# PEER experts in a decoder layer: the last 32 first keys leave the gathers of U as well as V, and dense blocks of U are multiplied with all tokens

## The chip, the cores and the metric

One NeuronCore of a Trainium2 chip (trn2) runs the kernel in one launch. The metric is device time in microseconds, the median of several executions; lower is better. TensorE does matrix products and transposes, ScalarE (ACT) activations and copies, VectorE (DVE) elementwise work and reductions, GpSimd (POOL) issues the gathers, SyncE (SP) issues plain loads.

## What is computed

A decoder layer for 256 tokens of width 2048, all in float32. The first half (input projection, attention, convolution, output projection, layer norm) gives `h`; it isn't touched. The second half is a retrieval of single-neuron experts (PEER) and is what the change is about:

```python
q = (h @ w_query).reshape(B, S, 8, 2, 128)
s = einsum('bshcd,hckd->bshck', q, sub_keys)          # 128 keys per half
top_s, top_i = top_k(s, 16)
cand = top_s[..., 0, :, None] + top_s[..., 1, None, :]
best_s, best_i = top_k(cand.reshape(..., 256), 16)
eid = i1 * 128 + i2                                   # first key, second key
g = softmax(best_s)
a = gelu(einsum('td,thkd->thk', h, expert_u[eid]))
y = einsum('thk,thkd->td', g * a, expert_v[eid])
out = layernorm(ALPHA * h + y)
```

So each token picks 8 heads x 16 = 128 experts of 16384; each expert is a row of U and a row of V, 2048 floats (8 KB) each. An expert's number is 128 times its first key plus its second.

## The kernel before

The tokens lie in two tiles of 128 (t = 0, 1). A unit n = 8 t + h is one head of one tile, 16 units in all; a pick m = 16 n + k is one expert for each of the 128 tokens of the tile.

**Ids.** VectorE's `ids` (L1768) finds the 16 best experts of one unit. `first_ids` and `ids(0)` come first, the others between the dots at places listed in `IDS_AT` (L50).

**U side.** For each pick GpSimd's `gather_u` (L521) fetches 128 rows of U, one per token, by an indirect DMA into one of RU = 8 slots; a slot is free when its dot is done. VectorE's `dot` (L1821) multiplies the slot with the tokens and sums along the row. ScalarE's `unit` (L1394) makes the softmax numerators (`expo_gate`) and the gelu of the 16 dots of a unit (`gelu_unit`, which waits for those dots). VectorE's `gates_of` (L1828) makes the coefficients.

**V side, picks 0 to 143.** `gather_v` (L536) fetches 128 rows of V into one of RV = 7 slots. ScalarE's `scaled` (L1315) multiplies each row with its coefficient in place, and TensorE adds the transpose of the slot into PSUM (L996 to L1000: 16 transposes of 128x128 per pick). GpSimd works through one list: 64 U gathers first, then for each V gather m the U gathers up to 64 + 5 (m + 1) / 4.

**V side, picks 144 to 255.** VectorE's `add_row` (L1857) multiplies a slot with its coefficients and adds it to the tokens of tile 1; the last 12 picks are halved between VectorE (`add_right`) and TensorE (L1021).

**The dense experts.** First keys from 128 - FD = 88 on (FD = 40) are left out of the V gathers of units 0 to 13: the gather has a bound, `ROWS`, past which a row isn't fetched, and the coefficient is zeroed. Instead, for each of these 40 first keys the 128 rows of V are a block, loaded by SyncE with a plain 1 MB DMA into the U slots when the dots are done, and TensorE multiplies it with a 128x128 matrix of coefficients, second keys by tokens (`dense_mm`, L961: 4 matmuls of 512 columns per tile and block). To build these matrices the picks of a tile are transposed (`pick_transposes`, L939), VectorE's `hot_rows` (L1839) makes one-hot rows of first and second keys for 8 tokens (from tile 1 every second set of second keys comes from ScalarE's `key_rows`), TensorE's `dense_rows` (L948) multiplies them, and ScalarE's `dense_out` (L1371) copies the result out of PSUM. There are 16 such builds per tile; their places among the dots are `HOT0_AT` and `HOT1_AT`, among the V picks m = 93, 95, ... for tile 0 and 133, 134, ... for tile 1. The units 14 and 15 aren't part of it: their V rows are all gathered.

Every engine works through its program in the order written; between engines there are semaphores, `x.wait_ge(S[name], count)`. The loops that set the order are the loop over V picks on TensorE (L979) and on ScalarE (L1400), the loop over units and dots on VectorE (L1889) and GpSimd's list (L558 to L571).

## Time and profile before

| | |
|---|---|
| median of 3 runs | 1733.74 us (1732.56 to 1734.15) |
| the profiled execution | 1734.55 us, its span 1732.8 us |
| DMA | 615.55 MB, mean 355 GB/s |
| GpSimd's queue (gathers and some loads) | 485.32 MB, 68.2% of 16 engines' span |
| SyncE's queue (plain loads) | 128.99 MB, 20.7% |
| busy: TensorE, VectorE, GpSimd, ScalarE | 79%, 77%, 55%, 38% of the span |
| 256 dots (L1825) | 578.3 us on VectorE |
| 144 scalings (L1321) | 287.4 us on ScalarE, 319.8 us idle before |
| 100 row adds (L1861) | 235.1 us on VectorE |

How to read it: busy shares are means over stages with different limits, so the stretch in question has to be looked at. The idle time before an instruction comes with what ended it ("<-"). A matmul's duration in the profile holds its way through the array, so the distance of two starts is the rate; one fp32 matmul shows as two records, a transpose as one. The V stage lasts from about 664 to 1374 us, the dots from 466 to 1402 us, the rest of the V rows and the dense products to the end.

### The profile page before, as it was taken

The numbers are of one execution on the slowest core, as the hardware profiler recorded it, in microseconds if no ns is written. First come the engines' busy times: TensorE is split into PE (matmuls) and PEld (weight loads), VectorE is DVE, ScalarE is ACT, GpSimd is POOL, SyncE is SP. The second block draws the span as 40 slices with busy tenths as digits, with TensorE's granted clock in tenths as the row PEclk, the third lists the DMA queues.
The fourth block names the chain that finished last, engine by engine and source line by source line (L and its number), as shares of the span: only waits on it lengthen the run. The fifth ranks groups of instructions, "written<-read, shape, count | busy, mean of one in ns | idle before, by whom it ended". The sixth has DMA issues, their size and how long they took to land.

```text
span 1732.8 us, 19532 instructions
## 1 busy us (share of the span) xinstructions
PE 1363.6 (79%) x7442; PEld 1083.8 (63%) x7442; DVE 1339.1 (77%) x1907; ACT 654.9 (38%) x911; POOL 957.2 (55%) x591
## 2 busy tenths in 40 slices
PE   9999999999979913655555555577767799999976
PEld 8988999988668803554544455576667744444432
DVE  6666656666797999777757878887867877788898
ACT  5665456564201213344444544445557611000000
POOL 3210000000364677887787676788888455767782
PEclk9999999999989956677777787788888789999998
DMA  9876443466699999999999999999999999999997
GB/s 323 286 260 219 122 147 122 132 202 250 263 382 420 387 424 426 406 424 425 425 426 423 413 419 418 423 411 419 423 423 425 368 423 377 414 406 416 413 427 297
DMA packets 159390, 615.55 MB, mean 355 GB/s; under 512 B 20915, under 2 KB 74255, under 8 KB 96703
## 3 DMA queue, kind: packets, MB, share of 16 engines
q0 software_dynamic: 79232, 485.32, 68.2%
q1 hardware_dynamic: 80064, 128.99, 20.7%
q8 instruction: 58, 0.95, 0.2%
q14 instruction: 36, 0.29, 0.0%
HBM read 683.42 MB, written 2.10 MB: 396 GB/s over the span
## 4 chain that ended last, share of the span: by engine, by line
PE 28%; DMA 28%; POOL 17%; DVE 13%; issue 9%; ACT 3%; DVEq 2%; SPq 0%; POOLq 0%; ACTq 0%
DMA v_slot<-in_expert_v_dram,eid 22%; PE psum_all L596 14%; POOL u_slot L532 8%; POOL v_slot L551 7%; DVE u_slot L1825 7%; DMA u_slot<-in_expert_u_dram,eid 5%; PE psum_all L736 4%; PE psum_all L998 2%; POOL v_slot L554 2%; ACT v_slot L1321 1%; PE psum_all L761 1%; PE psum_all L717 1%; DVE xh L1861 1%; PE psum_all L623 1%; PE psum_all L621 1%
## 5 line engine op out<-in xcount | busy, mean ns | idle before, releaser
L1825 DVE SCALAR_TENSOR_TENSOR u_slot<-u_slot,xh 128x2048 f32<-128x2048 f32 x256 | 578.3, 2288 | 132.6 <-DMA u_slot<-in_expert_u_dram,eid 130.6
L998 PE MATMUL psum_all<-ident,v_slot 128*128 128x128 f32 x2304 | 389.5, 341 | 289.1 <-ACT v_slot L1321 288.9
L532 POOL DMA_INDIRECT u_slot<-in_expert_u_dram,eid x256 | 437.9, 1711 | 288.6 <-DVE u_slot L1825 116.0
L998 PEld LDWEIGHTS psum_all<-ident,v_slot 128*128 128x128 f32 x2304 | 350.7, 179 | 324.1 <-ACT v_slot L1321 319.8
L551 POOL DMA_INDIRECT v_slot<-in_expert_v_dram,eid x224 | 419.3, 1872 | 119.1 <-issue 65.1
L1321 ACT ACTIVATE v_slot<-v_slot,gate 128x2048 f32<-128x2048 f32 x144 | 287.4, 2000 | 319.8 <-DMA v_slot<-in_expert_v_dram,eid 319.6
L1861 DVE SCALAR_TENSOR_TENSOR xh<-v_slot,gate,xh 128x2048 f32<-128x2048 f32 x100 | 235.1, 2351 | 52.8 <-DMA v_slot<-in_expert_v_dram,eid 46.4
L1443 DVE TENSOR_TENSOR w_lo<-w_ring,w_hi 128x512 fp32r<-128x512 f32 x240 | 156.5, 687 | 79.9 <-ACT w_hi L1049 76.8
L596 PE MATMUL psum_all<-act_hi,w_hi 128*128 128x256 f32 x640 | 184.6, 289 | 1.1 <-DVE w_lo L1443 1.0
L596 PE MATMUL psum_all<-act_hi,w_lo 128*128 128x256 f32 x640 | 180.7, 282 | 0.0
L596 PE MATMUL psum_all<-act_lo,w_hi 128*128 128x256 f32 x640 | 180.6, 282 | 0.0
L1049 ACT ACTIVATE w_hi<-w_ring 128x512 fp32r<-128x512 f32 x240 | 139.4, 622 | 44.0 <-PE psum_all L596 40.8
L965 PE MATMUL psum_all<-u_slot,dense 128*128 128x512 f32 x320 | 146.0, 599 | 0.6 <-ACT dense1b L1381 0.6
L596 PEld LDWEIGHTS psum_all<-act_hi,w_hi 128*128 128x128 f32 x640 | 121.9, 191 | 13.3 <-issue 4.0
L761 PE MATMUL psum_all<-hT,wq_ring 128*128 128x258 f32 (+2 forms) x640 | 119.3, 346 | 10.3 <-DMA wq_ring<-in_w_query_dram 10.3
L596 PEld LDWEIGHTS psum_all<-act_lo,w_hi 128*128 128x128 f32 x640 | 122.1, 191 | 2.8 <-issue 0.5
L596 PEld LDWEIGHTS psum_all<-act_hi,w_lo 128*128 128x128 f32 x640 | 122.0, 191 | 0.0
L761 PEld LDWEIGHTS psum_all<-hT,wq_ring 128*128 128x128 f32 x640 | 104.6, 195 | 25.5 <-DMA wq_ring<-in_w_query_dram 10.7
L520 POOL DMA_DIRECT2D skeys<-in_sub_keys_dram x1 | 1.2, 1167 | 198.1 <-PE psum_all L596 198.1
L965 PEld LDWEIGHTS psum_all<-u_slot,dense 128*128 128x128 f32 x320 | 61.4, 193 | 77.6 <-issue 76.8
L1334 ACT ACTIVATE l2rs<-l2mv,eps 128x1 f32<-128x1 f32 x2 | 0.6, 294 | 253.1 <-DVEq L1876 253.1
L957 PE MATMUL psum_all<-hot,hot 128*128 128x40 f32 (+1 forms) x512 | 74.3, 313 | 20.0 <-DVE hot L1854 18.9
(296 smaller groups left out, 1688.0 us busy)
## 6 DMA issues: line engine op xcount, KB each, us to landing
w_ring<-in_w_in_dram SPq DMA_DIRECT2D x88, 512.0 KB, 4.8
u_slot<-in_expert_v_dram SPq DMA_DIRECT2D x40, 1024.0 KB, 8.7
wo_ring<-in_w_out_dram SPq DMA_DIRECT2D x32, 512.0 KB, 5.2
...
u_slot<-in_expert_u_dram,eid POOLq DMA_INDIRECT x256, 19.6
v_slot<-in_expert_v_dram,eid POOLq DMA_INDIRECT x256, 18.6
```

What stands on the lines that cost most here:

```text
L532: nc.gpsimd.indirect_dma_start(out=u_slot[m % RU][:, :], out_offset=None, in_=expert_u[0], in_offset=bass.IndirectOffsetOnAxis(ap=eid[:, n ...
L551: nc.gpsimd.indirect_dma_start(out=v_slot[m % RV][:, :], out_offset=None, in_=expert_v[0], in_offset=src, bounds_check=ROWS - 1, oob_is_er ...
L596: ins = nc.tensor.matmul(o, st, mv, start=(k == 0 and b == 0 and i == 0), stop=(k == KC - 1 and i == 2), skip_group_check=True)
L761: ins = nc.tensor.matmul(bank[QBANK[h % 2] + c][:, cols], wq_ring[j % 2][:, k // 4, k % 4, 256 * (h % 2) + 128 * c:256 * (h % 2) + 128 * c ...
L957: ins = nc.tensor.matmul(bank[4 * t + g % 2][:, FD * i:FD * i + FD], hot2[0:n, g % 2, i, :], hot1[0:n, g % 2, i, :], start=True, stop=True ...
L965: ins = nc.tensor.matmul(bank[(4 if t == 0 else 0) + q][:, :], src, u_slot[f % RD][:, 512 * q:512 * q + 512], start=(f == 0), stop=(f == F ...
L998: ins = nc.tensor.matmul(bank[(4 if n < PH else 0) + c // 4][:, P * (c % 4):P * (c % 4) + P], v_slot[m % RV][:, P * c:P * c + P], ident[:, ...
L1049: nc.scalar.activation(w_hi[:, n % RING, :], raw_item(n), ACT.Copy).then_inc(S["hi_done"], 1)
L1321: nc.scalar.activation(v_slot[m % RV][:, :], v_slot[m % RV][:, :], ACT.Copy, scale=gate[:, n, k:k + 1]).then_inc(S["v_scaled"], 1)
L1443: V.tensor_tensor(w_lo[:, n % RING, :], raw_item(n), w_hi[:, n % RING, :].bitcast(F32), ALU.subtract).then_inc(S["lo_done"], 1)
L1825: V.scalar_tensor_tensor(u_slot[m % RU][:, :], u_slot[m % RU][:, :], 1.0, xh[:, n // PH, :], ALU.mult, ALU.mult, accum_out=u_dot[:, n, k:k ...
L1861: V.scalar_tensor_tensor(xh[:, 1, :], v_slot[m % RV][:, :], gate[:, n, k:k + 1], xh[:, 1, :], ALU.mult, ALU.add)
```

## The change

- FD goes from 40 to 32, and these 32 first keys are left out of the gathers of U and V in all 16 units. The coefficient of a pick with such a first key is masked to zero in `gates_of`.
- For each of the 32 keys SyncE loads the 128 rows of U as a block of 1 MB into one of two new slots (`x_slot`; the U ring shrinks from 8 to 6, the V ring from 7 to 6). The 32 blocks make 128 block steps, j = 0 to 127, four per block. In a step TensorE transposes four 128x128 parts of the block (`u_transposes`), ScalarE copies them out of PSUM (`u_out`), and TensorE multiplies the parts of the step before with all 256 tokens (`u_dots`, four matmuls of 256 columns). After four steps ScalarE takes the gelu of the 128x256 products (`u_gelu`) into `wst`. Sixteen steps stand before V pick 0, then one at each pick, so the last gelu comes at pick 112. Before that, 32 transposes of the tokens (`h_transposes`, `h_out`) make the tokens' operand.
- The weight matrices hold softmax weights alone now, so their build needs no dots (`weights_of`); VectorE's `weigh` multiplies a built piece from PSUM with the gelu in `wst`, in place of `dense_out`. Builds of tile 0 stand at V picks 112 to 127 and from dot 198 on.
- `IDS_AT` spreads the ids of units 2 to 15 evenly: every 9.5 dots from dot 17 on. The scores lie by tile, since `wst` takes their place; `u_gelu` waits for the ids where it overwrites them.
- SyncE loads two of the query weights' blocks earlier, and the first two dense blocks of V go to the x slots.

```diff
-RU = 8
-RV = 7
+RU = 6
+RX = 2
+RV = 6
...
-FD = 40
-FA = 24
+FD = 32
 ROWS = (NKEY - FD) * NKEY
 SUM0_AT = 8
 G_TOK = 8
 NG_T = P // G_TOK
-PICKS = (P, P - 2 * TOPK)
-IDS_AT = {(0, 4): 1, (8, 9): 10, (9, 1): 11, (9, 9): 12, (10, 1): 13, (10, 9): 14, (11, 1): 15}
-IDS_AT.update({(n, 1): n + 1 for n in range(1, 9)})
+XORD = [*range(8), *range(16, 32), *range(8, 16)]
+XIDS = {8: PH + 1, 24: NU + 1, **{16 + i: PH + 2 + i for i in range(PH)}}
+X_FIRST = 16
+BUILD0_AT = V0_PICKS - NG_T
+PICKS0_AT = BUILD0_AT - 8
+BUILD1_AT = V0_PICKS + 5
+IDS_AT = {(0, 4): 1, **{divmod(17 + 19 * (n - 2) // 2, TOPK): n for n in range(2, NU)}}
 UNIT_AT = {(64 * (n - 3) + 4) // 5 + 4: n for n in range(4, 13)}
-HOT0_AT = {178 + 5 * b // 2: b for b in range(NG_T)}
+HOT0_AT = {198 + 5 * b // 4: b for b in range(NG_T)}
+WEIGH0_AT = {max(HOT0_AT) + 2 + i: NG_T - 2 + i for i in range(2)}
...
+    hT2 = at("hT2", [P, KC, SEQ], F32, o_act)
+    uT = at("uT", [P, 2, 4, P], F32, oc + 48 * K)
+    wst = at("wst", [P, FD, 2, P], F32, oc + 96 * K)
...
+        sp.wait_ge(S["wq_used"], 12)
+        sp.wait_ge(S["t1_mm"], 4)
+        for i in range(FD):
+            if i >= RX:
+                sp.wait_ge(S["ut_mm"], 4 * (i - RX + 1))
+            first = ROWS + NKEY * XORD[i]
+            sp.dma_start(x_slot[i % RX][:, :], expert_u[0][first:first + NKEY, :]).then_inc(s_xu[i % RX], 16)
...
+                                         in_offset=bass.IndirectOffsetOnAxis(ap=eid[:, n, k:k + 1], axis=0),
+                                         bounds_check=ROWS - 1, oob_is_err=False).then_inc(s_u[m % RU], 16)
...
-            pe.wait_ge(S["coef_ok"], (PH, NU - 2)[t])
-            n = PICKS[t]
-            units = slice(PH * t, PH * t + n // TOPK)
+            pe.wait_ge(S["weight_ok"], PH * (t + 1))
...
+        def h_transposes(i):
+
+            t, c0 = divmod(4 * i, KC)
+            if i >= 2:
+                pe.wait_ge(S["h2_ok"], i - 1)
+            for c in range(4):
+                ins = nc.tensor.transpose(bank[i % 2][:, P * c:P * c + P], xh[:, t, P * (c0 + c):P * (c0 + c) + P], ident[:, :])
+            ins.then_inc(S["h2_mm"], 1)
+
+        def u_transposes(j):
+
+            i, g = divmod(j, 4)
+            if g == 0:
+                pe.wait_ge(s_xu[i % RX], 16 * (i // RX + 1))
+            if j >= 2:
+                pe.wait_ge(S["ut_ok"], j - 1)
+            for c in range(4):
+                ins = nc.tensor.transpose(bank[j % 2][:, P * c:P * c + P],
+                                          x_slot[i % RX][:, 512 * g + P * c:512 * g + P * c + P], ident[:, :])
+            ins.then_inc(S["ut_mm"], 1)
+
+        def u_dots(j):
+
+            i, g = divmod(j, 4)
+            pe.wait_ge(S["ut_ok"], j + 1)
+            if g == 0 and i:
+                pe.wait_ge(S["xa_ok"], i)
+            for c in range(4):
+                ins = nc.tensor.matmul(bank[2][:, 0:SEQ], uT[:, j % 2, c, :], hT2[:, 4 * g + c, :],
+                                       start=(g == 0 and c == 0), stop=(g == 3 and c == 3))
+            if g == 3:
+                ins.then_inc(S["xs_mm"], 1)
+
+        def u_step(j):
+
+            if j < 4 * FD:
+                u_transposes(j)
+            if 0 < j <= 4 * FD:
+                u_dots(j - 1)
+
+        pe.wait_ge(S["h1_ok"], 1)
+        pe.wait_ge(S["score_ok"], len(JOBS))
+        for i in range(2 * KC // 4):
+            h_transposes(i)
+        pe.wait_ge(S["h2_ok"], 2 * KC // 4)
+        for j in range(X_FIRST):
+            u_step(j)
         for m in range(PE_PICKS):
             n, k = divmod(m, TOPK)
-            if m == 80:
+            u_step(X_FIRST + m)
+            if m == PICKS0_AT:
                 pick_transposes(0)
-            if m % 2 and 93 <= m < 93 + 2 * NG_T:
-                dense_rows(0, (m - 93) // 2)
+            if BUILD0_AT <= m < V0_PICKS:
+                dense_rows(0, m - BUILD0_AT)
...
-            if m >= V0_PICKS + 5:
-                dense_rows(1, m - V0_PICKS - 5)
+            if m >= BUILD1_AT:
+                dense_rows(1, m - BUILD1_AT)
...
+        def h_out(i):
+
+            t, c0 = divmod(4 * i, KC)
+            act.wait_ge(S["h2_mm"], i + 1)
+            nc.scalar.activation(hT2[:, c0:c0 + 4, P * t:P * t + P], bview(i % 2, 4, P), ACT.Copy).then_inc(S["h2_ok"], 1)
+
+        def u_out(j):
+
+            act.wait_ge(S["ut_mm"], j + 1)
+            nc.scalar.activation(uT[:, j % 2, :, :], bview(j % 2, 4, P), ACT.Copy).then_inc(S["ut_ok"], 1)
+
+        def u_gelu(i):
+
+            act.wait_ge(S["xs_mm"], i + 1)
+            if i in XIDS:
+                act.wait_ge(S["ids_ok"], XIDS[i])
+            nc.scalar.activation(wst[:, XORD[i], :, :].rearrange("p a t -> p (a t)"), bank[2][:, 0:SEQ], ACT.Gelu_apprx_tanh
+                                 ).then_inc(S["xa_ok"], 1)
+
+        def u_step(j):
+
+            if j < 4 * FD:
+                u_out(j)
+            if j and j % 4 == 0 and j <= 4 * FD:
+                u_gelu(j // 4 - 1)
...
+        for i in range(2 * KC // 4):
+            h_out(i)
+        for j in range(X_FIRST):
+            u_step(j)
         unit(3)
         for m in range(PE_PICKS):
             if m in UNIT_AT:
                 unit(UNIT_AT[m])
-            if m == V0_PICKS + 1:
-                unit(13)
+                if UNIT_AT[m] == 12:
+                    for n in range(13, NU):
+                        expo_gate(n)
+            if m == V0_PICKS + 4:
+                gelu_unit(13)
+            u_step(X_FIRST + m)
+            if m == PICKS0_AT:
+                picks_out(0)
             scaled(m)
...
+        def weights_of(n):
 
             dve.wait_ge(S["exp_ok"], n + 1)
             V.reciprocal(g_inv[:, n:n + 1], g_sum[:, n:n + 1])
+            dve.drain()
+            V.tensor_scalar(b_val[:, n, :], b_val[:, n, :], g_inv[:, n:n + 1], None, ALU.mult).then_inc(S["weight_ok"], 1)
+
+        def gates_of(n):
+
             dve.wait_ge(S["gelu_ok"], n + 1)
             dve.drain()
-            V.scalar_tensor_tensor(b_val[:, n, :], u_dot[:, n, :], g_inv[:, n:n + 1], b_val[:, n, :], ALU.mult, ALU.mult)
-            dve.drain()
-            V.scalar_tensor_tensor(gate[:, n, :], b_id[:, 0, n, :], float(NKEY - FD) if n < NU - 2 else float(NKEY),
-                                   b_val[:, n, :], ALU.is_lt, ALU.mult).then_inc(S["coef_ok"], 1)
+            V.tensor_scalar(kept[:, :], b_id[:, 0, n, :], float(NKEY - FD), -1.0, ALU.is_lt, ALU.mult)
+            V.tensor_tensor(gate[:, n, :], u_dot[:, n, :], b_val[:, n, :], ALU.mult)
+            dve.drain()
+            V.tensor_tensor(gate[:, n, :].bitcast(I32), gate[:, n, :].bitcast(I32), kept[:, :], ALU.bitwise_and
+                            ).then_inc(S["coef_ok"], 1)
...
+            if b >= 2:
+                weigh(t, b - 2)
+
+        def weigh(t, b):
+
+            g = NG_T * t + b
+            if b == 0:
+                dve.wait_ge(S["xa_ok"], FD)
+            dve.wait_ge(S["dense_mm"], g + 1)
+            cols = wst[:, :, t, G_TOK * b:G_TOK * b + G_TOK]
+            V.tensor_tensor(cols, bview(4 * t + g % 2, G_TOK, FD).rearrange("p t f -> p f t"), cols, ALU.mult
+                            ).then_inc(S["dense_ok"], 1)
...
-                if n and k == (10 if n < NU - 2 else 2):
+                if n and n <= 12 and k == 10:
+                    weights_of(n - 1)
+                if (n, k) == (13, 4):
+                    for u in range(12, NU):
+                        weights_of(u)
+                if n and n < NU - 1 and k == 10:
                     gates_of(n - 1)
                 m = TOPK * n + k
                 if m in HOT0_AT:
                     hot_rows(0, HOT0_AT[m])
+                if m in WEIGH0_AT:
+                    weigh(0, WEIGH0_AT[m])
                 if m in HOT1_AT:
                     hot_rows(1, HOT1_AT[m])
```

## Rows read from the trace of the kernel before

**Rows 1.** Windows: stretch, length, busy (x instructions) PE, PEld, DVE, ACT, POOL; PEclk, DMA share, GB/s.

```profile
700.00:750.00 50.00, 29.61 (x167) 26.77 (x165) 36.81 (x62) 23.19 (x15) 42.08 (x27) 0.74 1.01 410
1300.00:1350.00 50.00, 40.77 (x271) 38.84 (x270) 39.71 (x45) 39.10 (x67) 38.13 (x23) 0.80 1.01 425
```

**Rows 2.** The page: queue, ScalarE's scaling; sources L1321 and L551 (ns min/median/max, starts).

```profile
q0 software_dynamic: 79232, 485.32, 68.2%
...
L1321 ACT ACTIVATE v_slot<-v_slot,gate x144: 1985/2002/2022, 664.0 to 1366.7; 128x2048 f32<-128x2048 f32 x144
...
  DMA v_slot<-in_expert_v_dram,eid: 319.6, 115
...
DMA to landing us min/median/max: 9.9/19.4/28.5
```

**Rows 3.** Timeline of PE and ACT: start us, us, engine, line, operation, count [idle before].

```profile
565.21 14.22 PE L761 MATMUL psum_all<-hT,wq_ring 128*128 128x258 f32 x64
...
619.41 1.01 PE L777 MATMUL psum_all<-skT,qp 128*2 128x128 f32 x4 [13.31 <-ACT qp L1279]
...
666.03 9.65 PE L998 MATMUL psum_all<-ident,v_slot 128*128 128x128 f32 x64 [41.61 <-ACT v_slot L1321]
...
692.99 3.67 PE L998 MATMUL psum_all<-ident,v_slot 128*128 128x128 f32 x16 [5.04 <-ACT v_slot L1321]
...
1196.82 2.00 ACT L1321 ACTIVATE v_slot<-v_slot,gate 128x2048 f32<-128x2048 f32 x1 [2.60 <-DMA v_slot<-in_expert_v_dram,eid]
...
1198.87 1.97 PE L998 MATMUL psum_all<-ident,v_slot 128*128 128x128 f32 x16 [0.91 <-ACT v_slot L1321]
```

**Rows 4.** Timeline of DVE: first and last operation of one `ids`, two dots.

```profile
532.31 0.49 DVE L1775 MAX8 t_val<-scores 128x8 f32<-128x128 f32 x2 [10.35 <-ACT scores L1295]
...
541.67 0.18 DVE L1818 SCALAR_TENSOR_TENSOR eid<-b_id 128x16 uint32<-128x16 f32 x1
...
543.98 2.29 DVE L1825 SCALAR_TENSOR_TENSOR u_slot<-u_slot,xh 128x2048 f32<-128x2048 f32 x1
...
546.19 2.29 DVE L1825 SCALAR_TENSOR_TENSOR u_slot<-u_slot,xh 128x2048 f32<-128x2048 f32 x1
```

**Rows 5.** Groups by form, ACT: count | busy us, mean ns | idle before.

```profile
L1308 ACT ACT_TABLE_LOAD x15 | 19.2, 1283 | 0.3
...
L1308 ACT ACTIVATE b_val<-b_val,n_max,lnrs 128x16 f32<-128x16 f32 x16 | 6.4, 398 | 0.2
L1328 ACT ACTIVATE sum<-psum_all 128x512 f32<-128x512 f32 x8 | 4.1, 612 | 7.3 <-PE psum_all L987 7.3
...
L1295 ACT ACTIVATE scores<-psum_all 128x256 f32<-128x256 f32 x4 | 1.5, 384 | 26.4 <-PE psum_all L790 26.4
```

**Rows 6.** Groups by form, DVE: the operations of `hot_rows` in tile 0.

```profile
L1851 DVE TENSOR_TENSOR hot<-iota_key,pickT 128x1024 f32<-128x1024 f32 x16 | 19.5, 1216 | 0.0
...
L1854 DVE TENSOR_TENSOR hot<-hot,pickT 128x320 f32<-128x320 f32 x16 | 7.9, 492 | 1.2
L1848 DVE TENSOR_TENSOR hot<-iota_row,pickT 128x320 f32<-128x320 f32 x16 | 7.8, 486 | 0.0
```

**Rows 7.** Last stretch: the chain (start us, us, what), source L551, timeline of PE.

```profile
1400.18 2.29 DVE u_slot L1825
...
L551 POOL DMA_INDIRECT v_slot<-in_expert_v_dram,eid x224: 993/2008/3121, 621.9 to 1621.6; - x112
...
1670.85 3.60 PE L965 MATMUL psum_all<-u_slot,dense 128*128 128x512 f32 x8
1674.29 3.60 PE L965 MATMUL psum_all<-u_slot,dense1b 128*128 128x512 f32 x8
...
1676.05 0.30 issue
1676.35 2.17 POOL v_slot L554
...
1708.68 10.47 DMA v_slot<-in_expert_v_dram,eid
```

More of the change, by code:

```diff
@@ L7 @@
 U32 = mybir.dt.uint32
+I32 = mybir.dt.int32
 ALU = mybir.AluOpType
@@ L326, in build @@
     s_u = [nc.alloc_semaphore(f"s_u{i}") for i in range(RU)]
+    s_xu = [nc.alloc_semaphore(f"s_xu{i}") for i in range(RX)]
     s_v = [nc.alloc_semaphore(f"s_v{i}") for i in range(RV)]
@@ L414, in _ @@
                     load_wq(0, r)
+        sp.wait_ge(S["slot_used"], O(3, 7) + 1)
+        load_wq(1, 0)
+        load_wq(1, 2)
         sp.wait_ge(S["slot_used"], N_ITEMS)
         sp.dma_start(ln_b[:, :], ln1_b.partition_broadcast(P).rearrange("p a d -> p (a d)")).then_inc(S["s_lnb"], 16)
-        for q in range(3):
-            load_wq(1, q)
+        load_wq(1, 1)
         sp.wait_ge(S["h1_ok"], 1)
@@ L961, in dense_mm @@
         def dense_mm(t, f):
-            src = dense0[:, f, :] if t == 0 else dense1[f >= FA][:, f - FA * (f >= FA), :]
             for q in range(4):
-                ins = nc.tensor.matmul(bank[(4 if t == 0 else 0) + q][:, :], src, u_slot[f % RD][:, 512 * q:512 * q + 512],
+                ins = nc.tensor.matmul(bank[(4 if t == 0 else 0) + q][:, :], wst[:, f, t, :], d_slot[f % RD][:, 512 * q:512 * q + 512],
                                        start=(f == 0), stop=(f == FD - 1 and (t == 0 or q >= 2)))
@@ L1384, in build_out @@
-        def build_out(b):
-            if b == 8:
-                gelu_unit(14)
-            if b % 2 == 0:
-                if b == 0:
-                    act.drain()
-                key_rows(b + 1)
-            dense_out(1, b)
+        def h_out(i):
[5 more added lines that the diff above has]
+            nc.scalar.activation(uT[:, j % 2, :, :], bview(j % 2, 4, P), ACT.Copy).then_inc(S["ut_ok"], 1)
@@ L1413, in _ @@
                 picks_out(1)
-                expo_gate(14)
-                expo_gate(15)
-            if m >= V0_PICKS + 5:
-                build_out(m - V0_PICKS - 5)
-        for b in range(TOPK - 5, NG_T):
-            build_out(b)
-            if b == NG_T - 4:
-                sums_out(1)
-        gelu_unit(15)
+            if m >= BUILD1_AT and (m - BUILD1_AT) % 2 == 0:
+                if m == BUILD1_AT:
+                    act.drain()
+                key_rows(m - BUILD1_AT + 1)
+        for b in range(PE_PICKS - BUILD1_AT, NG_T):
+            if b % 2 == 0:
+                key_rows(b + 1)
+        sums_out(1)
+        for n in (14, 15):
+            gelu_unit(n)
         act.wait_ge(S["coef_ok"], NU)
@@ L1731, in first_ids @@
             dve.wait_ge(S["score_ok"], 1)
-            src = scores[:, 0, :, :]
+            src = scores[:, 0, 0, :, :]
             for a in range(2):
@@ L1772, in ids @@
                 dve.wait_ge(S["score_ok"], h + 1 if h < 2 else h + 3)
-            src = scores[:, 2 * h + t, :, :]
+            src = scores[:, t, h, :, :]
             for a in range(2):
@@ L1914, in _ @@
             hot_rows(1, b)
+        for b in (NG_T - 2, NG_T - 1):
+            weigh(1, b)
         V.tensor_scalar(xh[:, 1, :], xh[:, 1, :], ALPHA, None, ALU.mult)
@@ L1918, in _ @@
             if m == PE_PICKS + TOPK:
-                gates_of(NU - 1)
+                for u in (NU - 2, NU - 1):
+                    gates_of(u)
             if m == TOPK * NU - 10:
```

94 lines of the change are left out of this document (37 added, 57 removed).

## The prediction

> **What bounds the kernel now.** I read the windows view by stretches first. From 700 us on the DMA engines are busy all the time (share 1.01 at 410 to 425 GB/s), while VectorE, GpSimd and TensorE each have slack [rows 1]. Who waits for whom says the same: ScalarE's scaling of the V rows takes 144 x 2.00 us, and 319.6 us of idle time before it end with the landing of a V gather [rows 2]. The scalings start at 664.0 and 1366.7 us for the first and the last of 144 [rows 2]: 702.7 / 143 = 4.91 us a V step. In that time 1.25 U gathers and one V gather land. A U gather is 128 rows of 8 KB, 1.049 MB. GpSimd's queue moved 485.3 MB [rows 2]; without 268.4 MB of U, 33.6 MB of unbounded V gathers (32) and about 19.6 MB of GpSimd's plain loads, 163.7 MB are left for the 224 bounded V gathers, 0.73 MB each or 70%. The bound drops first keys from 88 on (69% remain), so a dropped row costs no bytes. A step is thus 1.31 + 0.73 = 2.04 MB, and 2.04 / 0.42 = 4.86 us: the V stage runs at the pace of DMA.
>
> TensorE has two levels. Sixteen V transposes take 1.97 us at full clock (about 0.113 us apart) and 3.67 us at half [rows 3]. The query matmuls of 258 columns come in pairs of records, 64 records in 14.22 us, 0.222 us each [rows 3].
>
> **Bytes.** With FD = 32 a quarter of the rows is dropped, from U too: a gather is 0.79 MB. U loses 67.1 MB, V grows by 4.0 MB (201.3 against 197.3), the dense blocks of V lose 8.4 MB and those of U add 33.6 MB. Sum: -37.9 MB, 90 us at 420 GB/s. That is the gain on offer. But a V step of the new stage moves 0.98 + 0.79 + 0.26 (a quarter of a U block) = 2.03 MB, as much as before: while U blocks run, nothing is saved per step. The saving lies before and behind that stage.
>
> **Before the first V row: +38 us.** The ids of eight units move to every 9.5 dots from dot 17 on. Dots are 2.21 us apart, one `ids` takes 10 us [rows 4]. ScalarE's `gelu_unit(2)` waits for dot 48, and TensorE stands 13.3 us for it before the last scores at 619.4 [rows 3]. Up to dot 48 there were two ids behind dot 17 (units 2 and 3); now there are four (2 to 5): +20 us and a microsecond of weights, so the last scores start at 640.5 and end at 647. Then new work stands ahead of the first V row: 32 transposes of the first layer's result in 8 groups, at half clock about 0.91 us each group, 8 us; 16 block steps on TensorE at 4 x 0.113 + 8 x 0.222 = 2.23 us and some warming, 39 us; `unit(3)`, which now comes behind them, some 3.4 us (two table loads of 1.28 us, three small operations [rows 5]) and the eviction. Together 647 + 8 + 39 + 4 + about 4 of start latencies = 702 against 664.0. The first 64 dots end about 687, so they hide behind this; the two x slots are free from about 572, half-way through the 64 query records of 565.2, when the third quarter of the query weights is used up [rows 3], so their blocks have landed by then.
>
> **The V steps with U blocks: 112 x 5.8 us.** I look for what is queued behind the new waits. On ScalarE the eviction of block step 16+m stands ahead of `scaled(m)`, and it waits for four transposes which on TensorE stand behind V row m-1, which waits for `scaled(m-1)`. So the two engines go round one ring, with no step ahead. At full clock: 20 transposes, the last with its drain, 2.42; semaphore 0.05; eviction of 128x512 0.61; scaling 2.00; semaphore 0.05 [rows 3, 5]: 5.13 us. The eight dot records (1.77 us) hide beside eviction and scaling. At every fourth step a gelu follows the dots instead: 2.42 + 1.77 + 0.05 + 0.38 (a 256-column eviction [rows 5]) + 2.00 + 0.05 = 6.67. Mean 5.52. Nine units on ScalarE (3.4 us each, 2.5 of them beside TensorE) add 0.08. Already this is above the 4.86 of DMA.
>
> The clock: of 5.52 us TensorE works 1.81 + 0.45 + 1.77 = 4.0 at full clock. Between 700 and 750 it was granted 0.74, working in short bursts between waits of 1 to 5 us; between 1300 and 1350, with shorter gaps, 0.80 [rows 1]. The new steps leave gaps of 1 us, and 2.5 at every fourth. At half clock a step is bound by TensorE: 3.6 + 0.9 + 3.55 = 8.05, at the fourth 10.8, mean 8.7. At a grant of 0.95 (nine tenths of the time at full): 0.9/5.60 + 0.1/8.7 = 0.172, 5.8 us. I take this; the ends are 5.5 (full throughout) and 6.4 (grant 0.83 by the same formula, near the 0.80 row). VectorE needs 1.25 x 2.21 + 1.25 x 10/9.5 = 4.1 us a step, GpSimd 2.25 issues of about 2.1 us, 4.7: both below.
> 702 + 650 = 1352 at step 112.
>
> The Trainium skill, "TensorE: Matmul & The Clock Gate", Part 4, says that a PE transpose does not count as work for the clock gate like a matmul. Here the trace differs: 64 V transposes and nothing else, after 41.6 us of idle time, took 9.65 us [rows 3], where 64 at half clock would be 14.6 and at full 7.3, so they do raise the clock. By that rule the step would be nearer 8.7 than 5.5; I give it a rival.
>
> **From step 112 to the end of the dots: 222 us.** `weigh(0, 0)`, at dot 200, waits for the last gelu of U, step 112. GpSimd sends U 64 + 1.25(m+1) ahead of V m, so VectorE is at dot 200 some four steps earlier and stands. With six slots, U 207 waits for it and V 115 behind U 207 and 208. Then VectorE owes: 55 dots 121.6; 13 `hot_rows` of tile 0 at about 0.35 + 1.25 + 0.35 (a 1024-wide compare and two operations of 256 elements, 320 before [rows 6]) 25.4; 16 of tile 1, half without the wide one, 21.6; 32 `weigh` of 256 elements, which no row shows: from below 0.33 (the 256-wide share of the 320-wide 0.41 from start to start), from above 1.22 (the 1024-wide compare); I take 0.45, near the 320-wide row, 14.4; gates and weights 4. Sum 187. Moreover `hot_rows(0, b)` waits for the build b-2, which stands on TensorE behind V row 109+b, gathered only after dot 197+1.25b: a ring of issue 4, landing 10 (the shortest of a V gather was 9.9 [rows 2]), scaling 2, transposes and build 4 to 7 us around three dots and two builds of VectorE (13 us). Walking it through, some four stalls of 9 us: 36, between 0 and 50. 1352 + 222 = 1574; the dots of before end at 1402.4 [rows 7].
>
> **The last stretch: 318 us, before 330.4.** A dense block costs TensorE 2 x 3.43 us [rows 7], so 8 blocks less are 55 us less, but they lie beside V gathers. Before, 73 bounded V gathers (V 151 to 223) from about 1404 to 1621.6 came every 2.98 us [rows 7]. With 6 slots and 0.79 MB (0.26 MB/us beside the blocks' 0.15) a row takes 3.0 to 3.3: about 61 rows until the last block is loaded at +190. The other 45 go at GpSimd's 2.47 (2.17 and 0.30 issue gap), as now, +111; then the last landing 10.5 and 13.6 to the end [rows 7]. That is 325. By bytes alone 117 MB at 0.413 and the tail are 297. I take 318.
>
> **Sum.** 1574 + 318 = 1892 of span; the profiled run is 1734.55 for a span of 1732.8, and 0.8 over the median: 1893 us.
>
> **Rivals.**
> - *DMA stays the bound* (the other side). If ScalarE and TensorE kept a step under DMA's 4.86, the 37.9 MB would be worth 90 us: 1644. For it: share 1.01 throughout. Against it: the ring above, whose terms all have rows. It decides below 4.95 us a step: 702 + 112c + 187 + 290 = 1734. A part of this could come out as no change.
> - *A mild loss*: the ring runs at DMA's pace in part, no stalls behind step 112: 702 + 560 + 187 + 318 = 1767. For it: semaphore and drain may overlap more than I add.
> - *The clock falls*: grant near the 0.74 of V rows alone: half the time at each level, 1/(0.5/5.52 + 0.5/8.7) = 6.8 a step; 702 + 762 + 222 + 318 = 2004; at half clock throughout 2216. For it: the grants of rows 1; against it: the 64 transposes and the query matmuls, which ran at full clock [rows 3], like which the dots are. The Trainium skill's Part 4, named above, speaks for it too.
> - *Dropped U rows still cost*: the 70% above speaks against it, and 67 MB would only make a slower result slower. No chance of its own.
>
> **Chances.** Forecast (ring, 1790 to 1985) 0.77; DMA stays the bound 0.07, of which 0.02 about no change; mild loss 0.06; clock falls 0.10. Leaving out the first and most of the two others, the range is 1785 to 1990. A measurement of this kernel can tell 0.2% from no change: faster 0.05, same 0.02, slower 0.93.
>
> **What would show it.** Right: ScalarE's idle time in the V stage ends with TensorE's transposes, no longer with DMA; DMA share under 0.9 between 720 and 1350; V rows 5.5 to 6 us apart; the first scaling near 702; a wait of VectorE for ScalarE's gelu at dot 200; the dots' end near 1570. Wrong: a DMA share of 1.0 in the V stage, steps under 5 us, or a grant under 0.85 there.

## The result, and the profile after

The change made the kernel slower: 1875.55 us (median of 4 runs, 1874.48 to 1878.31) against 1733.95 us for the kernel before on the same chip (4 runs), a ratio of 1.0817 [1.0798, 1.0836]. 1893 was predicted, with a range of 1785 to 1990. The profiled execution took 1878.31 us for a span of 1876.6, so it stands 2.8 over the median.

The first reading is the page: its bytes and queues, the chain by engine, and two groups of ScalarE. L1385 is the scaling of a V row (L1321 before), L1443 the eviction of a U block's transposes.

```profile
DMA packets 162862, 579.72 MB, mean 309 GB/s; under 512 B 28776, under 2 KB 82116, under 8 KB 104564
...
q0 software_dynamic: 79232, 424.09, 59.8%
q1 hardware_dynamic: 83520, 154.16, 22.7%
...
PE 48%; ACT 18%; DVE 18%; DMA 10%; issue 3%; DVEq 2%; POOL 1%; POOLq 0%; SPq 0%; ACTq 0%
...
L1385 ACT ACTIVATE v_slot<-v_slot,gate 128x2048 f32<-128x2048 f32 x144 | 286.6, 1995 | 78.1 <-DMA v_slot<-in_expert_v_dram,eid 77.9
...
L1443 ACT ACTIVATE uT<-psum_all 128x512 f32<-128x512 f32 x128 | 76.2, 596 | 298.2 <-PE psum_all L1012 298.1
```

The bytes did what the change says: the gathers' queue moved 424.09 MB against 485.32 [rows 2], q1 25.2 MB more, the whole 579.72 against 615.55 MB, 35.8 less (37.9 were reckoned). And yet the end got later: the chain now runs 48% through TensorE and 10% through DMA. Before, its line was:

```profile
PE 28%; DMA 28%; POOL 17%; DVE 13%; issue 9%; ACT 3%; DVEq 2%; SPq 0%; POOLq 0%; ACTq 0%
```

ScalarE's scalings waited 77.9 us for V landings instead of 319.6 [rows 2]; 298.1 us of idle time have come up ahead of the new eviction, all of it ended by TensorE's transposes of a U block.

Four windows, the first and the third of them those of [rows 1], show what that does to the transfers (stretch, length, busy of PE, PEld, DVE, ACT, POOL; granted clock, DMA share, GB/s):

```profile
700.00:750.00 50.00, 39.07 (x253) 33.79 (x252) 41.83 (x71) 23.82 (x21) 39.43 (x26) 0.97 0.96 381
1200.00:1250.00 50.00, 37.62 (x235) 33.18 (x236) 24.89 (x26) 25.62 (x24) 26.86 (x19) 0.93 0.94 372
1300.00:1350.00 50.00, 37.38 (x293) 35.52 (x294) 29.77 (x44) 19.05 (x13) 15.88 (x10) 0.90 0.54 186
1450.00:1500.00 50.00, 50.00 (x241) 50.00 (x239) 39.87 (x52) 30.34 (x45) 42.98 (x24) 0.50 0.97 366
```

381 and 372 GB/s stand where the kernel before moved 410 and 419, and between 1300 and 1350 the engines of DMA are idle half the time (0.54, before 1.01 at 425). The clock, on the other hand, rose: 0.97 against 0.74 [rows 1].

Four points of the timeline cut the span into the stages of the prediction: the start of the first V scaling, the start of the scaling that follows 112 of them, the end of the last dot, and the end. The table has them for all kernels of this study, from the profiled execution of each, in us; "step" is the mean of the 112.

| kernel | first scaling | after 112 | step | dots' end | span | last stretch |
|---|---|---|---|---|---|---|
| before | 664.0 | 1211.7 | 4.89 | 1402.5 | 1732.8 | 330.3 |
| after | 687.6 | 1314.1 | 5.59 | 1543.2 | 1876.6 | 333.4 |
| e1_scale_ahead | 688.1 | 1255.7 | 5.07 | 1492.3 | 1825.5 | 333.1 |
| e2_u_later | 688.6 | 1312.7 | 5.57 | 1553.4 | 1886.8 | 333.4 |
| e3_no_u_blocks | 688.7 | 1311.0 | 5.56 | 1539.2 | 1873.1 | 333.9 |
| e4_ids_later | 670.9 | 1297.1 | 5.59 | 1528.2 | 1863.1 | 334.9 |
| e5_gelu_later | 690.2 | 1260.5 | 5.09 | 1498.7 | 1832.8 | 334.1 |
| e6_ahead_ids_list | 673.1 | 1230.4 | 4.98 | 1443.6 | 1777.0 | 333.4 |
| e7_before_rings6 | 667.7 | 1221.5 | 4.95 | 1420.5 | 1759.9 | 339.4 |
| e8_no_v_blocks | 687.8 | 1315.4 | 5.60 | 1549.3 | 1842.6 | 293.3 |

Before against after: +23.6 to the first scaling, +78.8 in the 112 steps (626.5 against 547.7), +38.3 from there to the dots' end (229.1 against 190.8), +3.1 in the last stretch: +143.8 together. By the rates of these stages, 12 of the 36 MB fell away ahead of the first scaling, none in the 112 steps (230 MB each), 12 from there to the dots' end and 11 in the last stretch.

The steps themselves, in ScalarE's timeline of after (start us, us, engine, line, operation, count [idle before]):

```profile
904.43 0.60 ACT L1443 ACTIVATE uT<-psum_all 128x512 f32<-128x512 f32 x1 [2.50 <-PE psum_all L1012]
904.92 2.00 ACT L1385 ACTIVATE v_slot<-v_slot,gate 128x2048 f32<-128x2048 f32 x1
909.41 0.60 ACT L1443 ACTIVATE uT<-psum_all 128x512 f32<-128x512 f32 x1 [2.49 <-PE psum_all L1012]
911.14 0.38 ACT L1450 ACTIVATE wst<-psum_all 128x256 f32<-128x256 f32 x1 [1.13 <-PE psum_all L1023]
911.42 1.99 ACT L1385 ACTIVATE v_slot<-v_slot,gate 128x2048 f32<-128x2048 f32 x1
915.90 0.60 ACT L1443 ACTIVATE uT<-psum_all 128x512 f32<-128x512 f32 x1 [2.49 <-PE psum_all L1012]
916.40 2.00 ACT L1385 ACTIVATE v_slot<-v_slot,gate 128x2048 f32<-128x2048 f32 x1
```

and TensorE's at the same time:

```profile
906.97 1.97 PE L1062 MATMUL psum_all<-ident,v_slot 128*128 128x128 f32 x16 [0.85 <-ACT v_slot L1385]
908.77 0.60 PE L1012 MATMUL psum_all<-ident,x_slot 128*128 128x128 f32 x4
909.21 1.89 PE L1023 MATMUL psum_all<-hT,uT 128*128 128x256 f32 x8
913.46 1.97 PE L1062 MATMUL psum_all<-ident,v_slot 128*128 128x128 f32 x16 [2.36 <-ACT v_slot L1385]
```

Each engine waits for the other in every step: ScalarE 2.49 us for the four transposes behind the sixteen of the last V row, TensorE 0.85 us for the next scaling. No scaling follows another directly, and none here waits for a landing. From scaling to scaling it is 911.42 to 916.40, 4.98 us; with a gelu in between 904.92 to 911.42, 6.50.

Behind the 112 steps, VectorE, GpSimd and ScalarE wait in turn. Timeline of after, one line of VectorE, one of GpSimd, and the four longest waits of ScalarE:

```profile
1315.47 0.43 DVE L1927 TENSOR_TENSOR hot<-iota_row,pickT 128x256 f32<-128x256 f32 x1 [37.41 <-PE psum_all L974]
...
1320.86 1.55 POOL L554 DMA_INDIRECT u_slot<-in_expert_u_dram,eid  x1 [22.44 <-DVE u_slot L1898]
...
1333.67 2.00 ACT L1385 ACTIVATE v_slot<-v_slot,gate 128x2048 f32<-128x2048 f32 x1 [13.85 <-DMA v_slot<-in_expert_v_dram,eid]
...
1360.36 2.00 ACT L1385 ACTIVATE v_slot<-v_slot,gate 128x2048 f32<-128x2048 f32 x1 [10.96 <-DMA v_slot<-in_expert_v_dram,eid]
...
1388.70 2.00 ACT L1385 ACTIVATE v_slot<-v_slot,gate 128x2048 f32<-128x2048 f32 x1 [12.23 <-DMA v_slot<-in_expert_v_dram,eid]
...
1417.43 2.00 ACT L1385 ACTIVATE v_slot<-v_slot,gate 128x2048 f32<-128x2048 f32 x1 [12.10 <-DMA v_slot<-in_expert_v_dram,eid]
```

VectorE stood 37.4 us behind dot 200, until TensorE had done the first weight build (L974), which stands there behind V row 111 and the last dots of the U blocks; GpSimd's next gather waited for a slot that VectorE had not read; ScalarE then lacked the V rows queued behind that gather. By this reading that is why the DMA share is 0.54 from 1300 to 1350; e6 puts it to the test.

### The profile page after: what moved, and what is told of

It is laid out like the page before. It is cut to its first block, busy times and chain, and to the rows that moved or that the text cites. A ratio compares the mean times of both kernels' runs of the same rounds, so it can differ in the third digit from the quotient of the medians.

```text
span 1876.6 us, 23007 instructions
## 1 busy us (share of the span) xinstructions
PE 1540.9 (82%) x8882; PEld 1258.2 (67%) x8882; DVE 1351.6 (72%) x1971; ACT 720.5 (38%) x1029; POOL 915.1 (49%) x591
## 2 busy tenths in 40 slices
DMA packets 162862, 579.72 MB, mean 309 GB/s; under 512 B 28776, under 2 KB 82116, under 8 KB 104564
## 3 DMA queue, kind: packets, MB, share of 16 engines
q0 software_dynamic: 79232, 424.09, 59.8%
## 4 chain that ended last, share of the span: by engine, by line
PE 48%; ACT 18%; DVE 18%; DMA 10%; issue 3%; DVEq 2%; POOL 1%; POOLq 0%; SPq 0%; ACTq 0%
PE psum_all L1062 15%; PE psum_all L614 12%; ACT v_slot L1385 12%; DMA v_slot<-in_expert_v_dram,eid 10%; DVE xh L1952 6%; DVE u_slot L1898 6%; PE psum_all L754 4%; PE psum_all L1023 4%; PE psum_all L1012 3%; ACT uT L1443 3%; PE psum_all L974 2%; PE psum_all L779 1%; PE psum_all L735 1%; POOL v_slot L572 1%; PE psum_all L641 1%
## 5 line engine op out<-in xcount | busy, mean ns | idle before, releaser
L554 POOL DMA_INDIRECT u_slot<-in_expert_u_dram,eid x256 | 431.7, 1686 | 333.4 <-DVE u_slot L1898 154.2
L572 POOL DMA_INDIRECT v_slot<-in_expert_v_dram,eid x256 | 446.4, 1744 | 285.7 <-PE psum_all L1062 123.8
L1062 PE MATMUL psum_all<-ident,v_slot 128*128 128x128 f32 x2304 | 326.1, 302 | 186.9 <-ACT v_slot L1385 186.9
L1062 PEld LDWEIGHTS psum_all<-ident,v_slot 128*128 128x128 f32 x2304 | 290.7, 156 | 233.4 <-ACT v_slot L1385 229.1
L1385 ACT ACTIVATE v_slot<-v_slot,gate 128x2048 f32<-128x2048 f32 x144 | 286.6, 1995 | 78.1 <-DMA v_slot<-in_expert_v_dram,eid 77.9
L1952 DVE SCALAR_TENSOR_TENSOR xh<-v_slot,gate,xh 128x2048 f32<-128x2048 f32 x100 | 235.1, 2351 | 56.5 <-DMA v_slot<-in_expert_v_dram,eid 48.2
L1023 PE MATMUL psum_all<-hT,uT 128*128 128x256 f32 x1024 | 247.2, 385 | 0.6 <-ACT uT L1443 0.2
L1023 PEld LDWEIGHTS psum_all<-hT,uT 128*128 128x128 f32 x1024 | 189.6, 196 | 22.5 <-issue 1.0
L1443 ACT ACTIVATE uT<-psum_all 128x512 f32<-128x512 f32 x128 | 76.2, 596 | 298.2 <-PE psum_all L1012 298.1
L981 PE MATMUL psum_all<-u_slot,wst 128*128 128x512 f32 x384 | 165.5, 592 | 0.0
L981 PEld LDWEIGHTS psum_all<-u_slot,wst 128*128 128x128 f32 x384 | 73.0, 190 | 91.8 <-issue 91.8
```

Of the source, the lines that this page charges most:

```text
L554: nc.gpsimd.indirect_dma_start(out=u_slot[m % RU][:, :], out_offset=None, in_=expert_u[0], in_offset=bass.IndirectOffsetOnAxis(ap=eid[:, n ...
L572: nc.gpsimd.indirect_dma_start(out=v_slot[m % RV][:, :], out_offset=None, in_=expert_v[0], in_offset=src, bounds_check=ROWS - 1, oob_is_er ...
L981: ins = nc.tensor.matmul(bank[(4 if t == 0 else 0) + q][:, :], wst[:, f, t, :], d_slot[f % RD][:, 512 * q:512 * q + 512], start=(f == 0), ...
L1023: ins = nc.tensor.matmul(bank[2][:, 0:SEQ], uT[:, j % 2, c, :], hT2[:, 4 * g + c, :], start=(g == 0 and c == 0), stop=(g == 3 and c == 3))
L1062: ins = nc.tensor.matmul(bank[(4 if n < PH else 0) + c // 4][:, P * (c % 4):P * (c % 4) + P], v_slot[m % RV][:, P * c:P * c + P], ident[:, ...
L1385: nc.scalar.activation(v_slot[m % RV][:, :], v_slot[m % RV][:, :], ACT.Copy, scale=gate[:, n, k:k + 1]).then_inc(S["v_scaled"], 1)
```

## The experiments

The theory: a ring of TensorE and ScalarE with no step ahead sets the V step; bytes saved elsewhere fall where other engines set the pace. The rivals: the blocks' bytes, the clock, the order of GpSimd's list, and the shorter rings of slots.

**e1_scale_ahead**: ScalarE scales a V row ahead of the U block's eviction, so that TensorE's next sixteen transposes are released a step early.

```diff
         unit(3)
+        scaled(0)
...
+            if m + 1 < PE_PICKS:
+                scaled(m + 1)
             u_step(X_FIRST + m)
...
-            scaled(m)
```

> ScalarE scales V pick m+1 ahead of the eviction of block step 16+m, so the two engines no longer wait for each other in a ring; nothing else moves. Ring theory: the step falls from 5.59 us to the pace of DMA, 2.03 MB at 0.40 to 0.42, 4.9 to 5.1 us; 112 steps give 55 to 78 us back, total 1798 to 1822. Byte theory (the step is bound by what the DMA engines can move beside the plain loads of U blocks, 360 to 380 GB/s in the trace): step and total stay, 1865 to 1880. Clock theory (TensorE is short of clock): the step stays above 5.4.

1824.20 us (1819.50 to 1827.19), 1.0510 [1.0487, 1.0534] of the kernel before: 51 us of the loss are gone by an exchange of two operations on one engine, and the step fell from 5.59 to 5.07, as expected, the total 2 us above the range expected. A window of e1 from the stage, and what ScalarE waited for between 700 and 1250 us (us in total, times, longest):

```profile
1200.00:1250.00 50.00, 42.30 (x290) 38.00 (x289) 27.11 (x28) 29.14 (x29) 33.98 (x23) 1.00 1.01 414
```

```profile
ACT v_slot L1385 <- DMA v_slot<-in_expert_v_dram,eid: 249.9, 99, 5.9
```

In after, between 700 and 1310, the list of ScalarE's waits reads:

```profile
ACT uT L1443 <- PE psum_all L1012: 272.0, 102, 4.2
ACT wst L1450 <- PE psum_all L1023: 29.1, 27, 1.1
```

The ring is what set the step: without it the wait is for DMA again, and DMA is at 1.01 and 414 GB/s there (1.00 and 404 over the 112 steps). It wasn't the clock: e1's windows from 700 to 1250 were granted 0.90 to 1.00, after's 0.93 to 0.97. But then a step costs 5.07, not less than the 4.89 before: it moves as many bytes.

**e3_no_u_blocks**: if the step were set by bytes, leaving out the loads of the blocks would show it.

```diff
             if i >= RX:
-                sp.wait_ge(S["ut_mm"], 4 * (i - RX + 1))
+                break
...
-                pe.wait_ge(s_xu[i % RX], 16 * (i // RX + 1))
+                pe.wait_ge(s_xu[i % RX], 16)
```

> Only the first two U blocks are loaded, the other 30 block steps use what lies in the two slots: the computation of the dense U products is left out for 30 keys, all instructions on TensorE and ScalarE stay. Ring theory: 1.77 MB a step instead of 2.03, yet the step stays at 5.5 to 5.6 us, total 1868 to 1878. Byte theory: the step falls to 1.77/2.03 x 5.59 = 4.9, total 1795 to 1810.

1878.06 us (1874.86 to 1881.26), 1.083 [1.0798, 1.0862], step 5.56 against 5.59. 31 MB fewer change the step by 0.03 us: bytes don't set it. So after's DMA share of 0.94 at 368 GB/s over the 112 steps was not a bound.

**e5_gelu_later**: the same ring, but the gelu of a block one step later, when its dots have long been done.

```diff
-            if j and j % 4 == 0 and j <= 4 * FD:
-                u_gelu(j // 4 - 1)
+            if j >= 5 and j % 4 == 1 and j <= 4 * FD + 1:
+                u_gelu((j - 5) // 4)
```

> On the changed kernel the gelu of a U block moves behind the eviction of the next block step, so that ScalarE no longer waits for TensorE's dots at every fourth pick; nothing else moves. Ring theory, term by term: the fourth step is 6.50 us against 4.98 of the others; it becomes 2.42 + 0.05 + 0.60 + 0.38 + 2.00 + 0.05 = 5.5, 1.0 us less at 28 steps: 28 us, total 1843 to 1855. Theory that the mean step is set by bytes or by GpSimd's issues: within 6 us of 1876.

1834.88 us (1834.53 to 1842.51), 1.0585 [1.0555, 1.0616]: 41 us better, more than expected. ScalarE's timeline of e5 around a gelu:

```profile
914.58 1.99 ACT L1385 ACTIVATE v_slot<-v_slot,gate 128x2048 f32<-128x2048 f32 x1
919.06 0.60 ACT L1443 ACTIVATE uT<-psum_all 128x512 f32<-128x512 f32 x1 [2.49 <-PE psum_all L1012]
919.56 0.38 ACT L1450 ACTIVATE wst<-psum_all 128x256 f32<-128x256 f32 x1
919.82 2.00 ACT L1385 ACTIVATE v_slot<-v_slot,gate 128x2048 f32<-128x2048 f32 x1
```

The step with the gelu is 919.82 - 914.58 = 5.24 us instead of 6.50: with 26 such steps, and two with a unit that gained 0.5 each, that is 34 of the 56 us by which the 112 steps got shorter (570.3 against 626.5). The rest goes with the clock. A window of after and the same of e5:

```profile
900.00:1000.00 100.00, 78.61 (x510) 68.18 (x508) 69.03 (x125) 52.69 (x51) 60.03 (x42) 0.97 0.96 367
```

```profile
900.00:1000.00 100.00, 81.59 (x555) 70.54 (x554) 75.40 (x153) 55.60 (x53) 69.91 (x46) 1.00 0.99 398
```

In every window of the stage from 700 to 1250 e5 was granted 1.00, after 0.93 to 0.97. After has 18 steps without a gelu in which the clock was at half for a while, and e5 has none: they took 6.2 us on average instead of 4.98, 22 us together. TensorE's gap of 2.36 us ahead of every fourth V row is gone with the gelu's wait; at the other rows 0.85 is left, and at every fourth step 1.05 us ahead of the dots, which now wait for the gelu. That the shorter gaps kept the clock up was not tried by itself. The ring itself is still there (2.49 us idle), and 4.98 is its price. (DMA's share is 0.99 at 401 GB/s over these steps, so little more was to be had.) e1 and e5 were not run together: e1 already ends at DMA's pace.

**e4_ids_later**: the fourteen ids of the V stage at other dots, so that only two lie between dots 17 and 48, as before.

```diff
-IDS_AT = {(0, 4): 1, **{divmod(17 + 19 * (n - 2) // 2, TOPK): n for n in range(2, NU)}}
+IDS_DOT = (17, 26, 49, 65, 70, 76, 82, 88, 94, 102, 112, 121, 131, 140)
+IDS_AT = {(0, 4): 1, **{divmod(IDS_DOT[n - 2], TOPK): n for n in range(2, NU)}}
```

> The ids of units 4 and 5 move behind dot 48, those of 5 to 10 closer together behind dot 65; the number of ids is the same. Theory that the last scores wait for dot 48 behind two more ids: they start at about 617 instead of 637, the first V scaling at 668 to 672 instead of 688, total 1856 to 1861. Rival (unit 3's dots or the V landings set the first scaling): it stays above 680, total 1870 to 1878.

1860.67 us (1857.11 to 1864.86), 1.0723 [1.0702, 1.0744], 15 us better. The first scaling starts at 670.9 instead of 687.6, and 15 of these 17 us reach the total. TensorE's last scores, of after and then of e4:

```profile
637.30 1.01 PE L795 MATMUL psum_all<-skT,qp 128*2 128x128 f32 x4 [32.30 <-ACT qp L1343]
```

```profile
621.35 1.01 PE L796 MATMUL psum_all<-skT,qp 128*2 128x128 f32 x4 [14.42 <-ACT qp L1344]
```

The wait of 32.3 us is back near the 13.3 of [rows 3]: two ids on VectorE are what stood ahead of dot 48.

**e2_u_later**: the theory for the stalls behind step 112 was that GpSimd sends U too far ahead there; a list in which U comes five V picks later (six U gathers) should free it.

```diff
-            while sent < min(TOPK * NU, TOPK * AHEAD + (m + 1) * 5 // 4):
+            while sent < min(TOPK * NU, TOPK * AHEAD + max(0, m + 1 - 5) * 5 // 4):
```

> GpSimd's list runs five V picks less of U ahead, so VectorE reaches dot 200 near step 112 and V picks stay in stock. Theory that the wait at dot 200 starves the V ring behind it: the four V gaps of 11 to 14 us between steps 115 and 131 and the wait of 37 us go, the dots' end comes 20 to 35 us earlier, total 1841 to 1856. Rival (the stretch behind step 112 is VectorE's own work or TensorE's half clock): within 8 us of 1876, since the dots that VectorE has not done ahead come on top.

1890.87 us (1888.54 to 1893.79), 1.0910 [1.0889, 1.0930]: 15 us slower than after: a miss, outside the range of the theory and of its rival. VectorE's waits between about 1300 and the dots' end, of after and then of e2:

```profile
DVE hot L1927 <- PE psum_all L974: 63.2, 11, 37.4
DVE u_slot L1898 <- DMA u_slot<-in_expert_u_dram,eid: 12.3, 6, 3.2
```

```profile
DVE u_slot L1898 <- DMA u_slot<-in_expert_u_dram,eid: 45.2, 8, 13.5
DVE hot L1927 <- PE psum_all L974: 13.1, 4, 8.3
```

The wait for builds did fall, from 63.2 to 13.1 us, and the stretch from dot 201 to dot 218 from 89.3 to 75.3. But the dots not done ahead were still to be done: dot 218 to the dots' end took 161.7 instead of 136.1, with 45.2 us of waits for U landings. The shift for the whole list moved the stall from tile 0 to tile 1; the next idea was a shift that is there around the wait and gone again afterwards.

**e6_ahead_ids_list**: e1 and e4 together, and a lag of U in the list that grows from V pick 89 to six gathers at 95 and is given back between 124 and 130.

```diff
+        LAG = {m: min(6, max(0, m - 89), max(0, 130 - m)) for m in range(TOPK * NU)}
...
-            while sent < min(TOPK * NU, TOPK * AHEAD + (m + 1) * 5 // 4):
+            while sent < min(TOPK * NU, TOPK * AHEAD + (m + 1) * 5 // 4 - LAG[m]):
```

> The scaling one pick ahead and the later ids together, and GpSimd's list six U picks behind between V picks 95 and 124 only, caught up by 130. From the two single runs 51 and 15 us add up, 1809; theory that the four V gaps of the first tile's builds can be had without the loss in the second tile: 15 to 30 us more, 1780 to 1796. Rival (VectorE and TensorE at half clock pace the builds however the list runs): 1802 to 1815. No theory puts it under 1734: first scaling 671, 112 steps of 5.05, at least 190 to the dots' end, 333 behind it.

1777.38 us (1775.26 to 1779.97), 1.0238 [1.0214, 1.0261]. 98 of the 142 us are back: 51 by e1 alone, 15 by e4 alone, so 32 by the lag and by the three together, 3 us more than expected. From step 112 to the dots' end e1 and e4 took 236.6 and 231.1 us, e6 213.2: most of the 32 lie there, where the lag alone is new (it was not run by itself). VectorE's first two waits, by their totals, in its stretch from 1238 to the dots' end at 1443.6, and the window in which after had 0.54:

```profile
DVE u_slot L1902 <- DMA u_slot<-in_expert_u_dram,eid: 14.3, 7, 4.1
DVE hot L1931 <- PE psum_all L976: 0.8, 1, 0.8
```

```profile
1300.00:1350.00 50.00, 37.09 (x225) 35.85 (x225) 43.51 (x53) 17.37 (x14) 40.10 (x22) 0.69 0.88 311
```

VectorE's waits for builds are gone, and the kernel is still 2.4% slower than before: +9.1 to the first scaling, +9.6 in the steps (557.3 against 547.7), +22.4 to the dots' end, +3.1 in the last stretch.

**e7_before_rings6**: the slots for the blocks are taken from the gathers (8 U and 7 V slots become 6 and 6). The kernel before, with nothing but that:

```diff
-RU = 8
-RV = 7
+RU = 6
+RV = 6
...
+    u_all = [at(f"u_slot{i}", [P, D], F32, u_home[i]) for i in range(8)]
+    u_slot = u_all[:RU]
+    d_slot = u_all[RU:] + [u_slot[(TOPK * NU - RU + i) % RU] for i in range(RU)]
```

> The kernel before with 6 U slots and 6 V slots instead of 8 and 7, nothing else. Theory that the shorter rings are a cost of their own in the change: V stage or last stretch get 10 us longer or more, total 1744 to 1760. Byte theory (DMA is full in both stretches, fewer gathers in flight only land sooner): 1730 to 1739.

1760.32 us (1758.94 to 1761.77), 1.0139 [1.0118, 1.0160]: the shorter rings alone cost 1.4%. By the table: +3.7, +6.1, +8.2 and +9.1. The 112 steps as one window, of the kernel before and then of e7:

```profile
664.00:1211.70 547.70, 325.79 (x1949) 295.57 (x1950) 432.24 (x726) 253.10 (x165) 426.17 (x254) 0.77 1.01 420
```

```profile
667.70:1221.50 553.80, 329.47 (x1947) 299.56 (x1948) 432.61 (x726) 253.42 (x165) 427.73 (x252) 0.75 1.00 412
```

The share is 1.00, next to as full as before, at 412 GB/s instead of 420. The rings are the only difference of the two kernels, so fewer gathers in flight are the likely reason; single windows of 50 us differ by more (410 to 426 before, 387 to 425 in e7), and only the whole stage shows it. How much of e6's remaining 44 us this is was not tried in after itself, whose missing slots went to the new work.

**e8_no_v_blocks**: the loads of the last 24 dense blocks of V left out, their waits kept.

```diff
                 sp.wait_ge(S["dense_used"], f - RD + 1)
+                continue
...
-            pe.wait_ge(s_d[f % RD], 16 * (f // RD + 1))
+            pe.wait_ge(s_d[f % RD], 16)
```

> The changed kernel without the plain loads of the last 24 dense blocks of V (the products use what lies in the slots: 24 of 32 keys are left out of the result). Theory that rows come every 3.2 us in the first part of the last stretch because V gathers share the DMA engines with the blocks: the rows go at VectorE's 2.47 us from the start, the last stretch falls from 333 to 295 to 305, total 1838 to 1850. Rival (the ring of 6 V slots or VectorE sets the pace): last stretch over 325, total 1868 to 1878.

1844.30 us (two runs 0.04 apart), 1.0625 [1.0599, 1.0651]; the last stretch is 293.3 instead of 333.4 us, and 31 of these 40 us reach the total (5 more went between step 112 and the dots' end, which these loads don't touch). While blocks load, the last stretch is bound by bytes: 25 MB are worth 40 us there. Behind them it is not, as the end of after's stretch shows, first in VectorE's timeline, then in GpSimd's:

```profile
1727.54 2.35 DVE L1952 SCALAR_TENSOR_TENSOR xh<-v_slot,gate,xh 128x2048 f32<-128x2048 f32 x1 [1.69 <-DMA v_slot<-in_expert_v_dram,eid]
1739.21 98.72 DVE L1952 SCALAR_TENSOR_TENSOR xh<-v_slot,gate,xh 128x2048 f32<-128x2048 f32 x40 [0.47 <-issue]
```

```profile
1799.57 2.16 POOL L572 DMA_INDIRECT v_slot<-in_expert_v_dram,eid  x1 [0.30 <-issue]
1802.04 2.17 POOL L572 DMA_INDIRECT v_slot<-in_expert_v_dram,eid  x1 [0.31 <-issue]
```

Up to 1739, while the last blocks land, VectorE waits for V rows (L1952 is its own scaling of the rows that don't go to TensorE); from there forty go without a gap at 98.72 / 40 = 2.47 us, and GpSimd issues at the same 2.47 without a wait. VectorE leads: from 1757 on each of these rows had landed 2.4 to 5.2 us before its operation began, and each of these issues ended 0.87 us after the end of one of VectorE's operations (the last section has more on that). DMA it is not, with 0.91 at 314 GB/s between 1800 and 1850. By this reading bytes saved on those rows are worth nothing; no run takes bytes from them alone.

## Why the prediction was right

The forecast case came true: a ring on TensorE and ScalarE, a higher clock, a stall behind step 112, and a last stretch that gives nothing back. Its terms, each with what the trace of after has:

- *First scaling* 702, measured 687.6. The last scores began at 637.3 (640.5 taken), so the two ids were right, a little smaller than the 21 us taken (619.4 to 637.3), and e4 shows them by themselves (16 us). From there to the first scaling it was 50.3 us against 61.5: transposes of the first layer's result 6.8 (8 taken), the sixteen block steps about 37 (39), and `unit(3)`, which with its latencies was taken at 8, ran almost wholly beside TensorE's last block steps. This step erred by adding in a row what overlaps.
- *Step* 5.8, measured 5.59 (650 and 626.5 for the 112). Plain steps are 4.98 and those with a gelu 6.50, where the row-by-row sum had 5.13 and 6.67: each 0.15 to 0.17 too long, 0.1 of it since a scaling starts 0.49 us after the start of an eviction whose record lasts 0.60, and 0.28 after a gelu of 0.38. The grant was 0.97 and 0.93, around the 0.95 taken. (3 x 4.98 + 6.50) / 4 = 5.36; with the 0.08 of units, and a grant of 0.96 in the prediction's own formula, 0.92 / 5.44 + 0.08 / 8.7 gives 5.61.
- *From step 112 to the dots' end* 222, measured 229.1. VectorE's wait at dot 200 was there, 37.4 us long where "some four steps" would be 22; but it was `hot_rows(0, 2)` that waited, for TensorE's build 0, and not `weigh` for ScalarE's gelu. The two come due at nearly the same time (the last gelu starts at 1313.76, the build at 1313.56), so the sum is nearly the same and the sign that was to show it was named wrongly. The four stalls were walked through as 9 us each; ScalarE's waits of 13.9, 11.0, 12.2 and 12.1 us answer to them. VectorE itself waited 38.1 us after that first wait (63.2 - 37.4 + 12.3), 36 taken. `weigh` came to 0.42 us (0.45 taken, with no row for it). Two sums in this term are off by under 1 us: the 16 builds of tile 1 add up to 21.2, and 187 and 36 to 223.
- *Last stretch* 318, measured 333.4, 15 too short. Sixty of VectorE's hundred V rows took 196 us beside the blocks (1543.2 to 1739.2: 3.27 us each; 3.0 to 3.3 and 190 us taken), forty at 2.47 us took 99, and the end with the last, narrower rows 39 (135 taken for the two). The pace of the forty was right, but it is VectorE's, where the prediction had GpSimd's. The prediction's own sum by rows was 325; taking 318, between it and 297 by bytes, made 7 of the 15 us.
- *The sum* 1892 of span, measured 1876.6: two terms 14.4 and 23.5 too long, two 7 and 15.4 too short. So part of the closeness is luck: errors of 38 us one way and 22.5 the other leave 15.4.

What it got wrong besides: "DMA share under 0.9 between 720 and 1350" as a sign. The share was 0.93 to 0.99 in the windows from 700 to 1300, though the transfers waited for a ring; over the 112 steps the rate fell from 420 to 368 GB/s, the share from 1.01 to 0.94, and only e3 settled that bytes were no bound. And the shorter rings, which had a price in the last stretch alone: in the kernel before, e7 shows 27.1 us of span for them (22.5 by the medians of runs on one chip), 9.1 in the last stretch and 6.1 in the 112 steps.

The rivals: *DMA stays the bound* needed steps under 4.95 us; with the ring broken they are 5.07 (e1) and 4.98 (e6), just above, as the equal bytes of a step said. *The clock falls* did not happen in the V steps. The prediction set the Trainium skill, "TensorE: Matmul & The Clock Gate", Part 4 (a PE transpose does not engage the fast clock as a matmul does) against the 64 transposes of [rows 3]. In the V steps, with 20 transposes and 8 dot records each, the grant was 0.93 to 0.97, so the fear was without ground there. Behind step 112 the clock did fall (0.50 to 0.74 in most windows from 1350 to 1550); the last section has a stretch that bears on the rule the other way.
